# Dividing the exponentials of an attention block on VectorE instead of GpSimd, in a decoder layer on eight cores

## The edit

The tensor operation that multiplies the block's exponentials by the reciprocal of their sum leaves GpSimd's program. The same operation stands in VectorE's program, directly behind the reciprocal. What waited for GpSimd's semaphore now waits for one that VectorE raises.

```diff
-        def divided(step):
-            n = step[1]
-            pool.wait_ge(d_rd, n + 1)
-            if n:
-                pool.wait_ge(p_t, n)
-            pool.h.tensor_tensor(pn_sb[:, :, :], p_sb[:, n % 2, :, 0:128],
-                                 rd_sb[:, :].unsqueeze(2).to_broadcast([128, 8, 128]), ALU.mult).then_inc(g_pn, 1)
...
-        do = {"N": divided, "ap": ap}
+        do = {"ap": ap}
...
-            pe.wait_ge(g_pn, n + 1)
+            pe.wait_ge(d_pn, n + 1)
...
             if n >= 2:
-                dve.wait_ge(g_pn, n - 1)
+                dve.wait_ge(d_pn, n - 1)
...
             if n:
-                dve.wait_ge(g_pn, n)
+                dve.wait_ge(d_pn, n)
             dve.h.reciprocal(rd_sb[:, :], den_sb[:, :]).then_inc(d_rd, 1)
+            dve.wait_ge(d_rd, n + 1)
+            if n:
+                dve.wait_ge(p_t, n)
+            dve.h.tensor_tensor(pn_sb[:, :, :], p_sb[:, n % 2, :, 0:128],
+                                rd_sb[:, :].unsqueeze(2).to_broadcast([128, 8, 128]), ALU.mult).then_inc(d_pn, 1)
```

More of the change, by code:

```diff
@@ L276, in build_program @@
     d_vn, d_pick, d_mx, d_sc = [semaphore(n) for n in ("d_vn", "d_pick", "d_mx", "d_sc")]
-    d_den, d_rd, d_mk, d_g1 = [semaphore(n) for n in ("d_den", "d_rd", "d_mk", "d_g1")]
+    d_den, d_rd, d_pn, d_mk, d_g1 = [semaphore(n) for n in ("d_den", "d_rd", "d_pn", "d_mk", "d_g1")]
     d_yg, d_wo, d_far, d_sq, d_sk = [semaphore(n) for n in ("d_yg", "d_wo", "d_far", "d_sq", "d_sk")]
-    g_pn, g_yg, g_ap = [semaphore(n) for n in ("g_pn", "g_yg", "g_ap")]
+    g_yg, g_ap = [semaphore(n) for n in ("g_yg", "g_ap")]
     wf_in = [semaphore(f"wf_in{i}") for i in range(NWF)]
```

## What the kernel has to compute

```python
def swiglu(h, w_gate, w_up, w_down):
    return (jax.nn.silu(h @ w_gate) * (h @ w_up)) @ w_down

def sliding_window_sink_attention(q, k, v, sinks):   # blocks of 128 queries, window 128
    ...
    scores = jnp.where(mask, scores, -jnp.inf)
    sink = sinks.astype(jnp.float32).reshape(N_KV_HEADS, rep)[None, None, :, :, None, None]
    m = jnp.maximum(jnp.max(scores, axis=-1, keepdims=True), sink)
    p = jnp.exp(scores - m)
    p = p / (jnp.sum(p, axis=-1, keepdims=True) + jnp.exp(sink - m))
    out = jnp.einsum('bngrqk,bnkgd->bngrqd', p.astype(v.dtype), vw)
    ...

x = x + 0.5 * swiglu(rmsnorm(x, ffn1_norm_g), ...)
h = rmsnorm(x, mix_norm_g)
...
y = concat([rmsnorm(y_attn), rmsnorm(y_gmlp)])
x = x + (y @ w_out + b_out)
x = x + 0.5 * swiglu(rmsnorm(x, ffn2_norm_g), ...)
return rmsnorm(x, final_norm_g)
```

## The kernel as it stood

| | |
|---|---|
| time, median of 3 runs | 1267.77 us (1267.24 to 1268.85) |
| time of the profiled execution | 1267.68 us |
| its span on the slowest core | 1266.1 us (cores: 1259.9 to 1266.1) |
| TensorE matmul busy | 1205.0 us, 95% of the span |
| VectorE busy | 522.5 us, 41% |
| ScalarE busy | 409.3 us, 32% |
| GpSimd busy | 189.4 us, 15% |
| division on GpSimd (L487), 16 times | 30.3 us, 1891 ns each |
| VectorE from 540 to 560 us, in attention blocks | 15.42 of 20 us busy |
| mean granted TensorE clock of the core | 0.983 |

### Profiler output for the unedited kernel

How to read it: one execution, slowest core, us unless ns; L and a number is a source line. 1 busy time by engine, 2 the same in 40 slices (tenths; PEclk the granted TensorE clock), 3 DMA queues, 4 the chain that set the end, 5 groups by cost and what they waited for, 6 DMA issues and landing times.

```text
span 1266.1 us, 17854 instructions; the slowest of 8 cores (1259.9 to 1266.1 us)
## 1 busy us (share of the span) xinstructions
PE 1205.0 (95%) x6474; PEld 594.1 (47%) x6474; DVE 522.5 (41%) x915; ACT 409.3 (32%) x553; POOL 189.4 (15%) x220
## 2 busy tenths in 40 slices
PE   6999999999999799999899999899998999999996
PEld 4466666654444344444344444344443444444445
DVE  3422332244346623375643365443755421241145
ACT  3311011224265222455323555215454122202203
POOL 0010000000011511014300124301143000000000
PEclk9999999999999899999999999999999999999998
DMA  8398343423464325644354643356444444464454
GB/s 176 80 175 181 57 68 67 86 48 59 73 110 80 63 48 86 115 75 71 66 88 79 106 80 68 56 101 117 68 73 70 72 68 69 86 136 70 83 117 133
DMA packets 37220, 111.55 MB, mean 88 GB/s; under 512 B 4112, under 2 KB 10768, under 8 KB 37136
## 3 DMA queue, kind: packets, MB, share of 16 engines
q0 software_dynamic: 24080, 92.65, 43.7%
q1 hardware_dynamic: 11824, 17.21, 4.6%
q10 hardware_dynamic: 1232, 0.56, 0.2%
HBM read 194.65 MB, written 8.39 MB: 160 GB/s over the span
## 4 chain that ended last, share of the span: by engine, by line
PE 81%; DMA 5%; DVE 5%; ACT 4%; issue 3%; POOL 1%; ACTq 0%; DVEq 0%; SPq 0%; POOLq 0%
PE psf L607 22%; PE psf L583 22%; PE psf L587 21%; PE psm L788 4%; DMA wm_sb<-win 3%; PE psm L699 2%; PE psm L722 2%; PE psm L635 2%; PE psm L711 1%; DVE x_sb L955 1%; DMA wf_sb<-wdn 1%; DVE pc_sb L1062 1%; PE psm L686 1%; DMA yr_sb<-xT 1%; ACT L847 1%
## 5 line engine op out<-in xcount | busy, mean ns | idle before, releaser
L583 PE MATMUL psf<-h_sb,wf_sb 128*128 128x512 bf16 (+1 forms) x1488 | 330.2, 365 | 0.0
L587 PE MATMUL psf<-h_sb,wf_sb 128*128 128x512 bf16 (+1 forms) x1488 | 328.5, 364 | 0.0
L607 PE MATMUL psf<-a_sb,wf_sb 128*128 128x512 bf16 (+2 forms) x1606 | 319.6, 357 | 2.3 <-DVE x_sb L985 1.2
L976 DVE TENSOR_TENSOR a_sb<-silu_sb,psf 128x512 bf16<-128x512 bf16 (+1 forms) x198 | 127.3, 643 | 409.9 <-PE psf L587 334.6
L857 ACT ACTIVATE silu_sb<-psf 128x512 bf16<-128x512 f32 (+1 forms) x198 | 111.1, 561 | 379.5 <-PE psf L583 372.4
L607 PEld LDWEIGHTS psf<-a_sb,wf_sb 128*128 128x128 bf16 x1606 | 156.9, 99 | 153.6 <-issue 13.9
L587 PEld LDWEIGHTS psf<-h_sb,wf_sb 128*128 128x128 bf16 x1488 | 145.6, 98 | 152.6
L583 PEld LDWEIGHTS psf<-h_sb,wf_sb 128*128 128x128 bf16 x1488 | 142.5, 98 | 149.8 <-issue 8.5
L985 DVE SCALAR_TENSOR_TENSOR x_sb<-psf,x_sb 128x512 f32<-128x512 f32 (+1 forms) x152 | 91.0, 604 | 166.4 <-PE psf L607 166.4
L478 POOL DMA_DIRECT2D wf_sb<-wup x85 | 45.8, 539 | 520.7 <-PE psf L587 314.0
L857 ACT ACT_TABLE_LOAD x39 | 50.0, 1283 | 116.7 <-PE psf L583 110.5
(11 more groups left out here) (96 smaller groups left out, 802.6 us busy)
## 6 DMA issues: line engine op xcount, KB each, us to landing
wf_sb<-wup POOLq DMA_DIRECT2D x85, 512.0 KB, 5.2
wf_sb<-wdn POOLq DMA_DIRECT2D x31, 704.0 KB, 6.9
wm_sb<-win POOLq DMA_DIRECT2D x28, 512.0 KB, 7.2
wm_sb<-wout POOLq DMA_DIRECT2D x16, 512.0 KB, 6.0
outT<-x_sb SPq DMA_DIRECT2D x24, 256.0 KB, 5.5
x_sb<-xT SPq DMA_DIRECT2D x2, 2048.0 KB, 14.4
x_sb<-xT SPq DMA_DIRECT2D x8, 384.0 KB, 5.5
outT<-x_sb SPq DMA_DIRECT2D x16, 128.0 KB, 1.9
```

The source lines that it names most:

```text
L583: m = pe.h.matmul(pg[:, 0:n], w[:, 0, d, :], h_sb[:, d, c0:c0 + n], start=d == 0, stop=d == 7)
L587: m = pe.h.matmul(pu[:, 0:n], w[:, 1, d, :], h_sb[:, d, c0:c0 + n], start=d == 0, stop=d == 7)
L607: m = pe.h.matmul(po[:, 0:n], w[:, l, k * 128:(k + 1) * 128], a_sb[:, l, c0:c0 + n], start=l == 0, stop=l == 10)
L976: dve.h.tensor_tensor(a_sb[:, lf % 11, c0:c0 + n], silu_sb[:, g % 2, 0:n], BANK["up", g][:, 0:n], ALU.mult).then_inc(d_a, 1)
```

## Measured

The kernel now needs 0.8% more time.

The changed kernel takes 1278.34 us against 1267.51 us for the kernel before, timed together: a ratio of 1.008 (95% interval 1.0063 to 1.0097), 10.8 us slower. Every kernel has some executions in which the cores of one die show a lower granted clock and the time is about 2% longer; the ratios are taken from the other executions alone, the medians from all four. In the mean of the eight cores the span of the profiled execution went from 1262.4 to 1272.4 us.

A forecast was written before the change was run, and what follows sets the result against it. TensorE was taken to bound the kernel, stopping for VectorE in attention blocks. To the 1267.51 us before, 10 us of queue waits and 3 us of lowered clock were added: 1281 us, between 1273 and 1289 us.

The forecast's parts named there:

- The queue: In VectorE's queue ahead of the next block's subtraction: the division lengthens TensorE's score waits, 10 us in all.
- 1.3 us a block: Division on VectorE: about 1.3 us, all added behind the reciprocal, 0.9 us after a ScalarE wait, 0.3 us in four blocks.
- held nobody up: Product on GpSimd before the change: three slots lay between it and the transposes, so it delayed nobody; no cost counted.
- the way to the other side: GpSimd normalizes earlier, 10.3 us of mask waits and others vanish, most of the shift hides: about 1261 us, chance faster 0.04.
- The lowered clock behind the longer waits: TensorE's matmuls behind score waits grown to near 3 us: they run at a lowered clock, 3 us added.

## Review

### Why the prediction was right, and where it was not

The main cause: VectorE works its queue in order, and the division was put ahead of the subtraction that frees the banks for the second half of the next block's scores. TensorE's waits on that subtraction rose from 11.8 to 26.0 us. With the same division on VectorE but one slot later, behind the subtraction, they were 11.8 us again, and the kernel took 1250.66 us, 28 us less than the changed kernel at 1278.34 us and less than the 1267.51 us before. The waits themselves are half of that, 14.2 us; nearly all the rest is the lowered clock that followed the longer waits, about 12 us by the estimate below.

- Direction and time were right: slower, 1281 us forecast, 1278.34 us measured. The queue, the mechanism of the forecast, is shown. But that the time came so close is luck: the sum left out a gain and put two losses too low, and these errors nearly offset each other. The direction hung on it too. By the figures below the vanished mask waits gave back 10.1 us of waiting and 4.9 us of clock, 15 us together; against the 13 us of loss that were forecast, 10 us in the queue and 3 us of clock, the kernel would have been faster.
- The cost of the division in VectorE's queue was forecast as 10 us in all. This step, "1.3 us a block, whole where the wide product had started directly behind the reciprocal, less where it had waited for ScalarE, little in four blocks", was right as far as the queue goes. With one wait added to the changed kernel, so that GpSimd's normalization could not run against the division, the score waits were 21.7 us, 9.9 us above the kernel before.
- Missed in this step: contention of the two engines. In the changed kernel GpSimd starts its normalization earlier and it meets the division, which then takes up to 2.78 us instead of 1.22. The score waits were 4.3 us longer for it, 26.0 us against 21.7 us where GpSimd was held back.
- The step that failed: that the product on GpSimd "held nobody up", since three slots lay between it and the transposes. Its own reader was not held up, but the work queued behind it on GpSimd was. The normalization came late, VectorE waited for it up to 3.7 us, its masks then ran against the next normalization (5.56 us for two that take 1.28), and TensorE waited 10.3 us for masks on the slowest core. These waits were 0 in the changed kernel, and 0 with no division on any engine, at 1255.89 us: so it is the empty queue of GpSimd that took them away, and not a later TensorE. The prediction had this only as the way to the other side. It did come, and was outweighed by contention and a lowered clock that the forecast had not counted in full.
- The lowered clock behind the longer waits, put at 3 us, was sized too low. As an estimate, half of TensorE's busy time in the stretches with a granted clock of 0.5 is lost; in the mean of the eight cores, that is 12.3 us in the stretches at or right behind score waits after the change, and 1.1 us before: 11.2 us more. The total hides this, because the mask waits had such stretches too, which cost 4.9 us before and are gone after. All stretches together cost 13.2 us before and 18.6 us after, 5.4 us more.

The sum that the runs give, in the mean of the cores: +9.9 us in VectorE's queue, +4.3 us of contention, +0.4 us of one wait of the transposes on the division, -10.1 us of mask waits, +5.4 us of clock, together +9.9 us. The mean span rose by 10.0 us. Other waits changed by less than 1 us each; those on weight loads, from 360 us on, are 0 to 4 us a core, 1.1 us in the mean of either kernel.

### What to carry to other kernels

An operation on an in-order engine is paid for by what stands behind it in that engine's queue, on the engine it leaves as much as on the one it joins. So look past its own reader: list the next three or four instructions behind it and ask which of them ends a wait of the bottleneck engine. Here the same operation, on the same engine, was worth 0.8% of loss in front of a step that TensorE waits for, and 1.3% of gain over the kernel before when it stood one slot later. And count what follows a wait: 14.2 us of longer score waits came with about 11 us lost to the lower clock.

### What was not expected of the hardware

- An engine that is held up by the other does not show as idle here. It shows as a longer instruction: 2.35 to 2.78 us for a division of 1.22 us, 5.56 us for two masks of 1.28 us, 3.15 us for a GpSimd product of 2.35 us. The subtraction, with one input in PSUM (the banks that TensorE writes), kept its 0.70 us even where GpSimd's product ran beside it: with the division one slot later it ran from 418.17 us, and GpSimd's product from 416.91 to 419.26 us.
- Score waits of 2.87 to 3.95 us were mostly followed by a lowered clock (1.2 GHz instead of 2.4 GHz), those of 1.82 to 1.89 us seldom. In the changed kernel the granted clock fell at or right behind 56 of 64 of the longer ones, eight on each core; it fell behind 5 of 40 of the shorter ones in the kernel before, and behind 3 of 40 with the division one slot later. The same wait can go either way: that of 1.89 us was followed by a lowered clock on three of the eight cores in either of these two kernels. Before, 11 matmuls behind it took 4.23 us on the slowest core. With the division one slot later they did so on core 0, but the slowest core kept the full clock:

```profile
415.27 0.39 PE L728 MATMUL ps_s<-kT_sb,q_sb 64*128 64x256 bf16 x4 [1.89 <-DVE p_sb L1038]
415.60 4.23 PE L599 MATMUL psf<-a_sb,wf_sb 128*128 128x512 bf16 x11
```

- Waits that vanish give clock back as well. With the division one slot later the score waits were those of before, 11.8 us, yet the mean span was 16.5 us shorter than before. The mask waits are 10.1 us of it, and the clock 6.4 us: 13.2 us were lost to it before, 6.8 us then, by the estimate above. Most of that stood at the two longest stops for masks, where the clock fell on all eight cores before. These are a stretch with its length, the busy time of TensorE's matmuls and weight loads, VectorE, ScalarE and GpSimd with the number of instructions, then granted clock, DMA share and GB/s, on the slowest core of each, first of before and then of the kernel with the division one slot later:

```profile
400.00:420.00 20.00, 18.11 (x112) 8.23 (x111) 12.62 (x23) 9.73 (x15) 7.22 (x5) 0.91 0.43 75
420.00:440.00 20.00, 16.66 (x102) 7.89 (x100) 11.88 (x20) 7.30 (x11) 9.32 (x7) 0.97 0.30 46
440.00:460.00 20.00, 16.81 (x70) 6.98 (x71) 6.40 (x7) 6.12 (x7) 5.28 (x4) 0.77 0.11 18
```

```profile
400.00:420.00 20.00, 18.11 (x111) 8.14 (x109) 14.44 (x25) 10.49 (x15) 5.31 (x4) 1.00 0.56 101
420.00:440.00 20.00, 20.00 (x132) 9.68 (x131) 15.79 (x30) 7.70 (x11) 5.94 (x3) 1.00 0.20 37
440.00:460.00 20.00, 18.55 (x93) 8.35 (x92) 4.97 (x8) 7.66 (x9) 9.76 (x7) 1.00 0.31 54
```

The lowest figure, 0.77, stands in the stretch of the first mask waits.
